# Weight slabs placed behind the solver's blocks, norm rows behind V's, and a DRAM zero fill in long rows

## The chip, the cores and the metric

The kernel runs on the 8 cores of one Trainium2 chip, each core on one batch element, with the same program and no exchange between cores. The metric is the device time of the slowest core in microseconds (us).

## What is computed

Two layers of a decoder trunk, over 2048 tokens of width 1024 for each batch element. Abridged from the reference:

```python
def hybrid_layer(x, ...):
    proj = x @ w_in                                   # 1024 -> 3608 columns
    q, k, v = silu(causal_short_conv(proj[qkv]))      # delta-rule group, 4 heads of 128, chunks of 64
    o_dn = gated_delta_rule_chunked(l2norm(q), l2norm(k), v, g, beta)
    o_dn = head_rms_norm(o_dn) * silu(dn_z)
    o_gla = gla_chunked(gq, gk, gv, log_f)            # 4 heads, keys of 64, values of 128
    o_gla = head_rms_norm(o_gla) * silu(g_z)
    y = concat(o_dn, o_gla) @ w_out                   # 1024 -> 1024
    return layer_norm(ALPHA * x + y, ln_g, ln_b)
# in the delta rule, for each chunk and head: lower = I + strict(kk * decay); triangular_solve(lower, rhs)
for l in range(2): x = hybrid_layer(x, weights[l])
```

## The kernel before

**Units of work.** A chunk is 128 tokens; a layer has 16, the kernel 32. One loop over `it` from -5 to 32 is written out for every engine, and iteration `it` finishes chunk `it`: its state update, its gates, the output projection `out_proj` (two halves, OP0 and OP1) and the norm. Iteration `it` also makes the token-major projections of chunk it+1 (Z, VG, ZG), and the projections, convolutions and triangular inverse of a pair of chunks that come later. Chunks 16 to 31 are layer 1, so Z, VG and ZG of iteration 15, keys of 13, q of 14 and v of 15 are the first to use layer 1's weights. In layer 0 the keys are first used in iteration -3, q and the GLA keys in -2, v, Z, VG and ZG in -1, and the output projection in 0.

**The ring.** In an even iteration TensorE makes KK = k k^T (two blocks), VectorE turns it into the tile `V` and SyncE writes V's two blocks to DRAM (`vd`) and reads them back in another order as `Vq`. GpSimd inverts the 16x16 diagonal blocks of all heads at once from there ("the solver": `join_pairs`, `join(4)`, `join(8)`), in 64 partitions. SyncE writes the results `Wq` and `Xq` to `wd` and reads them back as `XY16` (called XY in the trace). In the odd iteration that follows, TensorE waits for XY16 (`xy_in`) in `l16_p` and goes from 16 to 32 to 64 with small matmuls. `wd` holds blocks of which only the diagonal is ever written, so it is filled with zeros once at the start.

**Weights.** A layer's weights are nine slabs of 1024 x 512, float32 in DRAM and bf16 in SBUF (1 MB): K_, Q_, V_, GQK_, VG_, Z_, ZG_, WO0_, WO1_. Each has one slot, which layer 1's slab overwrites, so GpSimd waits for the last matmul of layer 0 on it (`a_filled`) before `load_w`. TensorE waits for a slab before its first use (`w_loaded`). GpSimd issues them all, in one queue with the bf16 copies of x (`load_x`).

**Order.** Every engine takes its program in the order in which it is written; a wait holds all that stands behind it on that engine. On SyncE that is: parameters, the zero fill, then in each iteration the residual rows `xr`, the norm rows `lng` and `lnb` (iterations 0 and 16 alone, and in 16 only when all norms of layer 0 are done), V's blocks, the store of the finished chunk, and the solver's results. On GpSimd the solver of an even iteration stands behind the norm scales of its chunk:

```python
stepped(e.tensor_copy(out=Wq[:, 1:240:34], in_=Vq[:, 1:240:34]))
join_pairs()
if it == -2:
    load_w(0, VG_)
    load_w(0, ZG_)
...
join(4)
...
join(8)
```

Of the kernel before, what the change touches and what calls it, by code (L numbers as in the profile page):

```python
# [16 lines left out]
NCH = 16  # L17
# [30 lines left out]
K_, Q_, V_, GQK_, VG_, Z_, ZG_, WO0_, WO1_ = range(NSLAB)  # L48
# [68 lines left out]
def build(layers):  # L117
# [15 lines left out]
    lng_d = din("ln_g", [DEPTH, D])  # L133
    lnb_d = din("ln_b", [DEPTH, D])
# [3 lines left out]
    wd_d = nc.dram_tensor("wd", [2, 64, 16 * 64 + 16], F32, kind="Internal").ap()  # L138

    with contextlib.ExitStack() as st:  # L140
# [119 lines left out]
        def layer(n):  # L260
            return n // NCH
# [7 lines left out]
        def a_filled(name, it):  # L269
            k = USE["a", name, it]  # L270
            return S["a%d_filled" % (k % 2)], k // 2 + 1
# [24 lines left out]
        def xy_rows(half):  # L296
            return XY16[64 * half:64 * half + 64].rearrange("p x c h j -> p (x c h) j")

        def wd_rows(half):

            return bass.AP(wd_d.tensor, 4 * 1040 * half, [[64, 64], [8 * 1040, 16], [1, 64]])

        def sp_prog(e):
# [6 lines left out]
            params(gain[:], gain_d)  # L310
            params(convw[:].rearrange("p l n j -> p (l n j)"), conv_d)
            e.wait_ge(S["state_zero"], 1)
            for half in range(2):
                e.dma_start(out=wd_rows(half), in_=xy_rows(half)).then_inc(S["w_zero"], 16)
            for it in range(FIRST, LAST + 1):
                main, tok, pre1, pre2, keys, turn = stages(it)
                n = it
                if main:
# [4 lines left out]
                    if layer(n):  # L323
                        e.wait_ge(S["stored%d" % (n % 2)], 16 * ((n - NCH) // 2 + 1))
                    e.dma_start(out=xr[:, n % 2, :], in_=src[c * 128:(c + 1) * 128, :]).then_inc(S["xr_in%d" % (n % 2)], 16)
                if n % NCH == 0 and main:
                    l = layer(n)
                    if l:
                        e.wait_ge(S["ln_done"], NCH * l)
                    e.dma_start(out=lng[:], in_=lng_d[l].partition_broadcast(128)).then_inc(S["ln_in"], 16)  # L330
                    e.dma_start(out=lnb[:], in_=lnb_d[l].partition_broadcast(128)).then_inc(S["ln_in"], 16)
                if pre1:
                    b = it // 2 + 1
                    e.wait_ge(*emptied("i0", "KK", it))
                    e.dma_start(out=bass.AP(vd_d.tensor, 0, [[128, 128], [8 * 2064, 4], [1, 128]]),
                                in_=V[:, 0]).then_inc(S["v_out"], 16)
                    e.wait_ge(*emptied("i1", "KK", it))
                    e.dma_start(out=bass.AP(vd_d.tensor, 32 * 2064, [[128, 128], [8 * 2064, 4], [1, 128]]),
                                in_=V[:, 1]).then_inc(S["v_out"], 16)
                    e.wait_ge(S["v_out"], 32 * (b + 1))  # L340
                    e.dma_start(out=Vq[:].rearrange("q (j i) -> q j i", j=16),
                                in_=bass.AP(vd_d.tensor, 0, [[2064, 64], [128, 16], [1, 16]])).then_inc(S["vq_in"], 16)
                o = n - 1
                if 0 <= o < NU:
                    dst = x1_d if layer(o) == 0 else y_d
# [17 lines left out]
        def pool_prog(e):  # L363
# [166 lines left out]
            for it in range(FIRST, LAST + 1):  # L530
# [4 lines left out]
                if it % 2 == 0:  # L535
# [14 lines left out]
                    if pre1:  # L550
                        e.wait_ge(S["vq_in"], 16 * (b + 1))
                        stepped(e.tensor_copy(out=Wq[:, 1:240:34], in_=Vq[:, 1:240:34]))
                        join_pairs()
                        if it == -2:
                            load_w(0, VG_)
                            load_w(0, ZG_)
                        if it == 12:
                            e.wait_ge(*a_filled("PJ1", 11))
                            load_w(1, K_)
                        if it == 14:  # L560
                            e.wait_ge(*a_filled("Z", 14))
                            load_w(1, Z_)
                        join(4)
                        if it == 14:
                            e.wait_ge(*a_filled("VG", 14))
                            load_w(1, VG_)
                        join(8)
                        e.tensor_copy(out=Xq[:], in_=q_ap(Wq, 256, 0, [[1, 16], [16, 16]])).then_inc(S["sol_ready"], 1)
                else:
# [24 lines left out]
                        tt(sqs[:], kT[:], kT[:], ALU.mult).then_inc(S["sqk_ready"], 1)  # L594
                    if it > FIRST:
                        load_x(it + 7)
                    if it == -3:
                        load_w(0, V_)
                        load_w(0, Z_)
                    if it == -1:  # L600
                        e.wait_ge(S["xy_in"], 32)
                        load_w(0, WO0_)
                        load_w(0, WO1_)
                    if it == 13:
                        e.wait_ge(*a_filled("PJ3", 12))
                        load_w(1, Q_)
                        load_w(1, GQK_)
                    if it == 15:
                        e.wait_ge(*a_filled("ZG", 14))
                        load_w(1, ZG_)  # L610
                    if pre2:
                        halo_out("PJ2", it)
# [26 lines left out]
                    if it == 15:  # L639
                        e.wait_ge(*a_filled("OP0", 15))  # L640
                        load_w(1, WO0_)
                        e.wait_ge(*a_filled("OP1", 15))
                        load_w(1, WO1_)

        def pe_prog(e):
            def mm(out, lhsT, rhs, start=True, stop=True):
# [902 lines left out]
```

## Time and profile before

| | us |
|---|---|
| median of 3 runs | 1236.53 |
| lowest, highest | 1230.17, 1239.81 |
| the profiled execution | 1236.66 |
| its span on the slowest core (4) | 1235.1 |
| spans of the 8 cores | 1206.9 to 1235.1 |
| TensorE busy | 992.3 (80%) |
| VectorE busy | 616.6 (50%) |
| ScalarE busy | 539.6 (44%) |
| GpSimd busy | 502.6 (41%) |

All rows are from the slowest core. Times in them are us from the start of its span, durations in us unless marked ns. Busy shares are means over the whole span; iteration -1 lies at about 54 to 122 us, iteration 12 at 536 to 564, iteration 16 at 695 to 724.

### The profile page before, as it was taken

The page shows a single profiled execution, that of the slowest core. Times are in us where ns is not written, and L with a number is a line of the kernel's source. Part 1 is how long each engine was busy: PE and PEld are TensorE (multiplying, and loading weights), DVE is VectorE, ACT ScalarE, POOL GpSimd, SP SyncE. Part 2 cuts the span into 40 slices and gives each one's busy share as a digit, 9 for nine tenths or more (in the row PEclk, how much of TensorE's full clock was granted, in tenths as well). Part 3 has the DMA queues.
Part 4 walks back from the last instruction along what each step waited for, and adds up shares of the span by engine and source line. Part 5 has one row for each costly group of instructions (what it writes and reads, how often), then busy time and mean ns, then how long its engine had stood idle before and what let it go on. Part 6 is the DMA issues. An engine that isn't in the chain of part 4 may idle for free.

```text
span 1235.1 us, 34420 instructions; the slowest of 8 cores (1206.9 to 1235.1 us)
## 1 busy us (share of the span) xinstructions
PE 992.3 (80%) x12159; PEld 723.7 (59%) x12240; DVE 616.6 (50%) x1227; ACT 539.6 (44%) x1459; POOL 502.6 (41%) x1031
## 2 busy tenths in 40 slices
PE   3727889898988888897887967899898989888773
PEld 2615566666766666665655645566666766675541
DVE  2401555546464645556265453555646463655544
ACT  1402536363545445363442632636363544436241
POOL 4260442618162533527236243361717162442511
PEclk9868989999999999899798997999999998999886
DMA  7967131312113131315829443131312212131310
GB/s 102 160 98 123 29 83 33 95 30 74 36 45 78 44 83 47 83 29 106 131 54 171 66 90 83 46 83 29 83 45 65 48 42 70 38 75 38 74 35 35
DMA packets 136388, 85.76 MB, mean 69 GB/s; under 512 B 88448, under 2 KB 123424, under 8 KB 136224
## 3 DMA queue, kind: packets, MB, share of 16 engines
q1 hardware_dynamic: 112688, 56.17, 17.8%
q0 software_dynamic: 23536, 27.38, 15.7%
q8 instruction: 105, 1.72, 0.6%
q14 instruction: 59, 0.48, 0.1%
HBM read 83.13 MB, written 27.79 MB: 90 GB/s over the span
## 4 chain that ended last, share of the span: by engine, by line
PE 43%; issue 14%; POOL 13%; DMA 12%; ACT 12%; DVE 4%; SPq 1%; POOLq 0%; ACTq 0%; DVEq 0%
PE A L647 26%; PE I L647 12%; POOL s L365 8%; DMA XY<-wd 5%; DMA wd<-Xq 3%; ACT ET L1056 3%; ACT L1056 3%; ACT gA L1056 2%; DVE xr L1254 2%; DMA vd<-V 2%; DMA w<-w_in 1%; PE RO L647 1%; ACT oT L1056 1%; PE TB L647 1%; ACT og L1056 1%
## 5 line engine op out<-in xcount | busy, mean ns | idle before, releaser
L647 PE MATMUL A<-xT,w 128*128 128x256 bf16 (+1 forms) x2176 | 285.8, 288 | 39.3 <-DMA w<-w_in 13.8
L647 PEld LDWEIGHTS A<-xT,w 128*128 128x128 bf16 (+1 forms) x2176 | 213.4, 102 | 85.6 <-issue 47.0
L647 PE MATMUL A<-w,xT 128*128 128x512 bf16 x689 | 174.0, 395 | 14.7 <-issue 7.0
L647 PE MATMUL A<-w,oT 128*128 128x512 bf16 x510 | 120.9, 386 | 6.8 <-ACT zG L1056 2.7
L647 PEld LDWEIGHTS A<-w,xT 128*128 128x128 bf16 x768 | 72.4, 101 | 83.7 <-issue 18.3
L647 PE MATMUL A<-raw,dgw 128*128 128x256 f32 x768 | 119.3, 298 | 2.6 <-issue 0.7
L647 PEld LDWEIGHTS A<-raw,dgw 128*128 128x128 f32 x768 | 100.9, 192 | 9.9 <-issue 4.4
L365 POOL TENSOR_TENSOR rs<-vv,mhalf 128x4 f32<-128x4 f32 x64 | 89.2, 1393 | 9.2
L1496 DVE TENSOR_TENSOR_SCAN gB<-keep,gA 128x512 f32<-128x512 bf16 x16 | 19.7, 1230 | 145.3 <-ACT gA L1056 145.3
L1254 DVE SCALAR_TENSOR_TENSOR xr<-xr,A 128x512 f32<-128x512 f32 x64 | 43.5, 679 | 96.7 <-PE A L647 96.7
L1056 ACT ACTIVATE raw<-A 128x512 fp32r<-128x512 f32 x48 | 29.6, 618 | 140.9 <-PE A L647 140.9
L647 PEld LDWEIGHTS A<-w,oT 128*128 128x128 bf16 x512 | 48.2, 99 | 70.3 <-issue 22.9
L456 POOL CAST halo<-raw 128x6 fp32r<-128x6 f32 x96 | 18.5, 193 | 163.2 <-DVE raw L1261 106.2
L365 POOL TENSOR_TENSOR g<-sp,nA 128x8 f32<-128x8 f32 (+1 forms) x32 | 5.8, 202 | 188.4 <-ACT sp L1056 188.4
L1261 DVE CAST raw<-A 128x512 fp32r<-128x512 f32 x48 | 33.2, 691 | 62.4 <-PE A L647 62.3
L1056 ACT ACT_TABLE_LOAD x34 | 43.6, 1283 | 46.7 <-PE A L647 32.6
L647 PE MATMUL TB<-ones_bf,sqs 128*128 128x1 bf16 x256 | 10.9, 163 | 64.8 <-POOL sqs L365 64.8
L365 POOL TENSOR_TENSOR s<-s 64x256 f32<-64x256 f32 (+1 forms) x96 | 46.4, 483 | 14.1 <-POOL s L365 0.4
L1056 ACT ACTIVATE oT<-TB,gain 128x512 bf16<-128x512 bf16 x64 | 40.4, 685 | 24.5 <-PE TB L795 24.5
L647 PEld LDWEIGHTS TB<-ones_bf,sqs 128*128 128x128 bf16 x256 | 8.9, 97 | 67.8 <-issue 67.7
L1344 DVE BATCH_NORM_STATS2 bn<-xr 128x6 f32<-128x512 f32 x64 | 44.4, 694 | 7.3 <-DVE xr L1254 0.9
L1254 DVE SCALAR_TENSOR_TENSOR xr<-xr,rstd,lnb 128x1024 f32<-128x1024 f32 x32 | 45.4, 1419 | 3.7 <-DVE xr L1254 0.5
(182 smaller groups left out, 2119.7 us busy)
## 6 DMA issues: line engine op xcount, KB each, us to landing
xr<-x SPq DMA_DIRECT2D x32, 512.0 KB, 5.4
w<-w_in POOLq DMA_DIRECT2D x14, 1024.0 KB, 15.8
xa<-x POOLq DMA_DIRECT2D x32, 256.0 KB, 4.4
vd<-V SPq DMA_DIRECT2D x32, 256.0 KB, 2.6
XY<-wd SPq DMA_DIRECT2D x32, 256.0 KB, 5.1
x<-xr SPq DMA_DIRECT2D x16, 512.0 KB, 3.2
y<-xr SPq DMA_DIRECT2D x16, 512.0 KB, 3.0
w<-w_out POOLq DMA_DIRECT2D x4, 1024.0 KB, 14.5
```

The source lines that it names most:

```text
L365: return e.tensor_tensor(out=out, in0=in0, in1=in1, op=op)
L456: e.tensor_copy(out=halo[:, 2 * kind + k], in_=raw[:, u % 2, :, 257:260]).then_inc(S["halo_kept"], 1)
L647: return e.matmul(out, lhsT=lhsT, rhs=rhs, start=start, stop=stop)
L1056: return e.activation(out=out, in_=in_, func=func, **kw)
L1254: return e.scalar_tensor_tensor(out=out, in0=in0, scalar=sc, in1=in1, op0=op0, op1=op1)
L1261: e.tensor_copy(out=raw[:, u % 2, :, 4:260], in_=h2(a_bank(name, it)[:, :])).then_inc(a_sem(name, it, "read"), 1)
L1344: e.bn_stats(out=bn[:, half, :], in_=z).then_inc(S["bn_ready"], 1)
L1496: e.tensor_tensor_scan(out=gB[:], data0=keep[:], data1=gA[:], initial=0.0, op0=ALU.mult, op1=ALU.add).then_inc(S["gcum_ready"], 1)
```

## The change

Four things move; no arithmetic does.

- The zero fill of `wd` is written as 128 rows of 1024 elements and 128 rows of 16, where it was 2 x 1024 pieces of 64 elements.
- `lng` and `lnb` are fetched behind V's blocks and Vq of iterations 0 and 16, with the wait for `ln_done`, where they stood ahead of them.
- Layer 0: V_ and Z_ go from iteration -3 into the solver of -2 (Z_ first); VG_ and ZG_ go from there to iteration -1, behind the wait for `xy_in` and ahead of WO0_ and WO1_.
- Layer 1: K_ from the solver of 12 to iteration 11; Q_ and GQK_ from 13 into the solver of 12; VG_ from the solver of 14 to iteration 15, ahead of ZG_; WO1_ from the end of 15 into the solver of 16. V_ (13), Z_ (solver of 14), ZG_ (15) and WO0_ (end of 15) stay.

```diff
--- before.py
+++ after.py
@@ -310,8 +310,9 @@
             params(gain[:], gain_d)
             params(convw[:].rearrange("p l n j -> p (l n j)"), conv_d)
             e.wait_ge(S["state_zero"], 1)
-            for half in range(2):
-                e.dma_start(out=wd_rows(half), in_=xy_rows(half)).then_inc(S["w_zero"], 16)
+            zeros = XY16[:].rearrange("p x c h j -> p (x c h j)")
+            e.dma_start(out=bass.AP(wd_d.tensor, 0, [[1040, 128], [1, 1024]]), in_=zeros).then_inc(S["w_zero"], 16)
+            e.dma_start(out=bass.AP(wd_d.tensor, 1024, [[1040, 128], [1, 16]]), in_=zeros[:, 0:16]).then_inc(S["w_zero"], 16)
             for it in range(FIRST, LAST + 1):
                 main, tok, pre1, pre2, keys, turn = stages(it)
                 n = it
@@ -323,12 +324,6 @@
                     if layer(n):
                         e.wait_ge(S["stored%d" % (n % 2)], 16 * ((n - NCH) // 2 + 1))
                     e.dma_start(out=xr[:, n % 2, :], in_=src[c * 128:(c + 1) * 128, :]).then_inc(S["xr_in%d" % (n % 2)], 16)
-                if n % NCH == 0 and main:
-                    l = layer(n)
-                    if l:
-                        e.wait_ge(S["ln_done"], NCH * l)
-                    e.dma_start(out=lng[:], in_=lng_d[l].partition_broadcast(128)).then_inc(S["ln_in"], 16)
-                    e.dma_start(out=lnb[:], in_=lnb_d[l].partition_broadcast(128)).then_inc(S["ln_in"], 16)
                 if pre1:
                     b = it // 2 + 1
                     e.wait_ge(*emptied("i0", "KK", it))
@@ -340,6 +335,12 @@
                     e.wait_ge(S["v_out"], 32 * (b + 1))
                     e.dma_start(out=Vq[:].rearrange("q (j i) -> q j i", j=16),
                                 in_=bass.AP(vd_d.tensor, 0, [[2064, 64], [128, 16], [1, 16]])).then_inc(S["vq_in"], 16)
+                if n % NCH == 0 and main:
+                    l = layer(n)
+                    if l:
+                        e.wait_ge(S["ln_done"], NCH * l)
+                    e.dma_start(out=lng[:], in_=lng_d[l].partition_broadcast(128)).then_inc(S["ln_in"], 16)
+                    e.dma_start(out=lnb[:], in_=lnb_d[l].partition_broadcast(128)).then_inc(S["ln_in"], 16)
                 o = n - 1
                 if 0 <= o < NU:
                     dst = x1_d if layer(o) == 0 else y_d
@@ -552,18 +553,18 @@
                         stepped(e.tensor_copy(out=Wq[:, 1:240:34], in_=Vq[:, 1:240:34]))
                         join_pairs()
                         if it == -2:
-                            load_w(0, VG_)
-                            load_w(0, ZG_)
+                            load_w(0, Z_)
+                            load_w(0, V_)
                         if it == 12:
-                            e.wait_ge(*a_filled("PJ1", 11))
-                            load_w(1, K_)
+                            e.wait_ge(*a_filled("PJ3", 12))
+                            load_w(1, Q_)
+                            load_w(1, GQK_)
+                        if it == 16:
+                            load_w(1, WO1_)
                         if it == 14:
                             e.wait_ge(*a_filled("Z", 14))
                             load_w(1, Z_)
                         join(4)
-                        if it == 14:
-                            e.wait_ge(*a_filled("VG", 14))
-                            load_w(1, VG_)
                         join(8)
                         e.tensor_copy(out=Xq[:], in_=q_ap(Wq, 256, 0, [[1, 16], [16, 16]])).then_inc(S["sol_ready"], 1)
                 else:
@@ -594,19 +595,18 @@
                         tt(sqs[:], kT[:], kT[:], ALU.mult).then_inc(S["sqk_ready"], 1)
                     if it > FIRST:
                         load_x(it + 7)
-                    if it == -3:
-                        load_w(0, V_)
-                        load_w(0, Z_)
                     if it == -1:
                         e.wait_ge(S["xy_in"], 32)
+                        load_w(0, VG_)
+                        load_w(0, ZG_)
                         load_w(0, WO0_)
                         load_w(0, WO1_)
-                    if it == 13:
-                        e.wait_ge(*a_filled("PJ3", 12))
-                        load_w(1, Q_)
-                        load_w(1, GQK_)
+                    if it == 11:
+                        e.wait_ge(*a_filled("PJ1", 11))
+                        load_w(1, K_)
                     if it == 15:
                         e.wait_ge(*a_filled("ZG", 14))
+                        load_w(1, VG_)
                         load_w(1, ZG_)
                     if pre2:
                         halo_out("PJ2", it)
@@ -640,7 +640,6 @@
                         e.wait_ge(*a_filled("OP0", 15))
                         load_w(1, WO0_)
                         e.wait_ge(*a_filled("OP1", 15))
-                        load_w(1, WO1_)
 
         def pe_prog(e):
             def mm(out, lhsT, rhs, start=True, stop=True):
```

GpSimd, iterations -3 to -2: `sqs<-kT` is the sum of k's squares of iteration -3, `g8` to `elast` the decay terms behind it. Before:

```order
L365 TENSOR_TENSOR sqs<-kT 128x1024
L376 DMA xa<-x 128x1024
L383 DMA w<-w_in 128x8x512 x2
L365 TENSOR_TENSOR g8<-sp16,nA 128x8
L365 TENSOR_TENSOR g3<-sp16,nA 128x8
```

and after:

```order
L366 TENSOR_TENSOR sqs<-kT 128x1024
L377 DMA xa<-x 128x1024
L366 TENSOR_TENSOR g8<-sp16,nA 128x8
L366 TENSOR_TENSOR g3<-sp16,nA 128x8
L366 TENSOR_TENSOR neglbr<-sp16,lnk 128x8
```

The two slab loads ahead of the decay terms are gone. GpSimd, iteration -1, behind the first solver, where the loads stand behind the wait for XY16. Before:

```order
L365 TENSOR_TENSOR sqs<-qT 128x1024
L445 CAST raw<-zero3 128x2x3 x2
L365 TENSOR_TENSOR sqs<-kT 128x1024
L376 DMA xa<-x 128x1024
L383 DMA w<-w_out 128x8x512 x2
L456 COPY halo<-raw 128x6 x2
```

and after:

```order
L366 TENSOR_TENSOR sqs<-qT 128x1024
L446 CAST raw<-zero3 128x2x3 x2
L366 TENSOR_TENSOR sqs<-kT 128x1024
L377 DMA xa<-x 128x1024
L384 DMA w<-w_in 128x8x512 x2
L384 DMA w<-w_out 128x8x512 x2
L457 COPY halo<-raw 128x6 x2
```

Four slabs stand where two stood. SyncE, iteration 16, from the store of chunk 14 to that of chunk 15. Before:

```order
L348 DMA x1<-xr 128x1024
L325 DMA xr<-x1 128x1024
L330 DMA lng<-ln_g 128x1024
L331 DMA lnb<-ln_b 128x1024
L335 DMA vd<-V 128x4x128
L338 DMA vd<-V 128x4x128
L341 DMA Vq<-vd 64x16x16
L348 DMA x1<-xr 128x1024
```

and after:

```order
L349 DMA x1<-xr 128x1024
L326 DMA xr<-x1 128x1024
L330 DMA vd<-V 128x4x128
L333 DMA vd<-V 128x4x128
L336 DMA Vq<-vd 64x16x16
L342 DMA lng<-ln_g 128x1024
L343 DMA lnb<-ln_b 128x1024
L349 DMA x1<-xr 128x1024
```

V's blocks now stand ahead of the norm rows and their wait.

## Rows read from the trace of the kernel before

**Rows 1.** The page: shares of the chain that ended last, by engine.

```profile
PE 43%; issue 14%; POOL 13%; DMA 12%; ACT 12%; DVE 4%; SPq 1%; POOLq 0%; ACTq 0%; DVEq 0%
```

**Rows 2.** SyncE's transfer issues: start us, us, queue, line, operation, tiles, count.

```profile
89.03 0.63 SPq L330 DMA_DIRECT2D lng<-ln_g  x1
...
504.41 1.31 SPq L359 DMA_DIRECT2D XY<-wd  x2
...
548.92 0.58 SPq L341 DMA_DIRECT2D Vq<-vd  x1
...
576.77 1.31 SPq L359 DMA_DIRECT2D XY<-wd  x2
...
631.04 0.58 SPq L341 DMA_DIRECT2D Vq<-vd  x1
...
714.98 0.33 SPq L330 DMA_DIRECT2D lng<-ln_g  x1
```

**Rows 3.** GpSimd in the start, by time; idle before and releaser in brackets.

```profile
34.00 1.79 POOL L383 DMA_DIRECT2D w<-w_in  x2
...
64.15 0.19 POOL L552 COPY Wq<-Vq 64x8 f32<-64x8 f32 x1 [13.27 <-DMA Vq<-vd]
...
66.68 1.84 POOL L383 DMA_DIRECT2D w<-w_in  x2 [0.54 <-POOL Wq L365]
...
78.52 0.60 POOL L568 COPY Xq<-Wq 64x256 f32<-64x256 f32 x1
```

**Rows 4.** The chain that ended last, in the start: start us, us, what.

```profile
2.87 18.45 DMA w<-w_in
...
46.77 13.13 DMA vd<-V
...
86.18 9.17 DMA XY<-wd
```

**Rows 5.** Transfer issues of the whole run; the last number is us to landing.

```profile
vd<-V SPq DMA_DIRECT2D x32, 256.0 KB, 2.6
XY<-wd SPq DMA_DIRECT2D x32, 256.0 KB, 5.1
...
wd<-XY SPq DMA_DIRECT2D x2, 256.0 KB, 15.8
```

**Rows 6.** Landings of single slabs, issued at 66.7, 96.0, 560.0 and 590.1.

```profile
w<-w_in POOLq DMA_DIRECT2D x1, 1024.0 KB, 11.8
w<-w_out POOLq DMA_DIRECT2D x1, 1024.0 KB, 13.8
w<-w_in POOLq DMA_DIRECT2D x1, 1024.0 KB, 10.5
w<-w_in POOLq DMA_DIRECT2D x1, 1024.0 KB, 25.4
```

**Rows 7.** TensorE at five places, by time.

```profile
109.92 3.03 PE L647 MATMUL A<-w,xT 128*128 128x512 bf16 x7 [3.54 <-issue]
...
570.72 3.23 PE L647 MATMUL A<-xT,w 128*128 128x256 bf16 x16 [5.95 <-DMA w<-w_in]
...
679.70 1.67 PE L647 MATMUL A<-w,xT 128*128 128x512 bf16 x7 [0.16 <-issue]
...
720.06 3.61 PE L647 MATMUL A<-w,oT 128*128 128x512 bf16 x16
...
750.69 1.19 PE L647 MATMUL I<-XY,V 32*32 32x64 f32 x64
```

**Rows 8.** One stretch of 11 us: engines' busy us, clock, DMA share, GB/s.

```profile
598.00:609.00 11.00, 10.99 (x134) 10.17 (x132) 2.91 (x9) 3.11 (x6) 0.00 (x0) 0.50 1.14 148
```

**Rows 9.** GpSimd in iterations 15 and 16, by time.

```profile
667.94 0.91 POOL L383 DMA_DIRECT2D w<-w_in  x1
...
713.72 2.05 POOL L365 TENSOR_TENSOR rs<-vv,mhalf 128x4 f32<-128x4 f32 x1
...
727.50 0.19 POOL L552 COPY Wq<-Vq 64x8 f32<-64x8 f32 x1 [11.16 <-DMA Vq<-vd]
```

## The prediction

> **What bounds the kernel now.** I read first the shares of the chain that ended last [rows 1]. TensorE has 43%, and the rest is split between "issue", GpSimd, transfers and ScalarE: no engine is the bound. The chain goes round a ring, once for two iterations: V's blocks go to DRAM, GpSimd solves them, the result goes back to DRAM and comes in as XY16, TensorE works from there to the next V. Whatever delays one link of this ring delays the end by as much, unless TensorE was late there anyway. Then I read the starts of SyncE's transfers by time [rows 2]: from an XY issue to the next Vq issue it is 44.5 us in the middle of layer 0 (504.41 to 548.92), but 54.3 us in the pair where three slabs are in flight (576.77 to 631.04). So the places to price are those where the ring is longer than usual: the start, iterations 13 to 16, and there the links that a slab touches.
>
> **The start, V_ and Z_ off the V block.** GpSimd issues V_ and Z_ at 34.0 [rows 3]. V's second block goes out at 46.77 and lands 13.13 us later [rows 4], where the median is 2.6 [rows 5]; GpSimd sits idle 13.27 us for Vq. With the two slabs issued in the solver, 10.5 us of this goes, and some of Vq's own time; I take 11. What could still be moving are Q_ and GQK_, issued when K_ has landed (2.87 + 18.45 = 21.3). Three slabs took 25.4 us [rows 6], and these two have had over 22 us by 46.8, so at most 2 or 3 us of the 11 stay. The solver itself is unchanged: it holds two issues now (66.68, 1.84 us) and holds two after. From the solver's start to its Xq it is 14.4 us, so V_ and Z_ are in flight just as VG_ and ZG_ are now, and the write of Wq and Xq meets the same traffic. Z_ is issued 2.5 us into the solver and lands 11.8 us later, before the solver ends; V_ follows it by some 5 us and TensorE wants it after the sum of q's squares, which GpSimd makes after the solver. I price both at 0.
>
> **The start, norm rows.** lng and lnb (1 MB together) are issued at 89.03, behind the XY read, which takes 9.17 us from 86.18 [rows 2, 4] against a median of 5.1 [rows 5]. xr stays behind XY, as in every pair. So up to 4.1 us go; I take 3.5. The rows are fetched behind V's blocks of iteration 0 instead, at least an iteration ahead of their first use, and Vq is issued ahead of them: 0.
>
> **The start, zero fill.** Two transfers of 1,024 packets of 256 bytes, 15.8 us to landing [rows 5], become 128 packets of 4 KB and 128 of 64 bytes. K_, which TensorE waits for, took 18.45 us beside them, while a lone slab took 10.5 [rows 4, 6]. Of these 8 us most belongs to the x rows ahead of K_ on its queue. Two XY reads have the same packets and take 5.1 us in all, latency included, so the fill's share of the engines is about 3 to 4 us and the new form's perhaps 1. I take -2.5, bounds 0 and -5.
>
> **The start, VG_ and ZG_ behind XY.** This is the price. GpSimd issues the first slab when XY has landed (now 95.35, the end of the chain's row [rows 4]). The first slab issued there now, WO0_, landed 13.8 us later [rows 6], at 109.8. TensorE wants VG_ at 109.92 [rows 7]. VG_ takes WO0_'s place with three behind it instead of one: no slack, and I take a wait of 1.5 us. ZG_ is wanted some 9 us later and lands about 5 us after VG_. WO0_ and WO1_ become third and fourth; at 25.4/3 = 8.5 us a slab the train ends 34 us after XY, before out_proj of iteration 0 but across instructions that TensorE fetches by transfer; 0.5 for that. Start in all: -11 -3.5 -2.5 +1.5 +0.5 = **-15 us**.
>
> **K_, Q_ and GQK_ of layer 1.** TensorE waits 5.95 us for K_ at 570.72 [rows 7]. That wait gives back almost nothing: XY is issued at 576.77 [rows 2] and TensorE would reach the XY wait sooner and stand there. K_ moves to iteration 11 and runs beside TensorE's part of the ring (+0.5); the solver of iteration 12 then holds two issues for one (0.92 us each, half of the 1.84 [rows 3]), so +1. Its wait for PJ3 of 12 is for a bank filled before the solver starts: 0. Sum **+1.5 us**. Iteration 13 then has one slab instead of three. The ring there is 9.8 us longer than usual (54.3 - 44.5), and for 11 us of it TensorE ran at clock 0.50, the 1.2 GHz level, with the transfer engines fully busy [rows 8]. Part of that loss is the clock, which TensorE may lose all the same when it stands before the XY read. I take half: **-5 us**, bounds 0 and -9.
>
> **Z_, VG_, ZG_ of layer 1.** The solver of iteration 14 holds one issue fewer, and the XY read behind it meets no slab: **-2 us**, bounds -1 and -4. VG_ is now issued where ZG_ was, 667.94 [rows 9]; 11.8 us later is 679.7, and TensorE wants VG_ at 679.70 [rows 7]. With ring and XY earlier by 2 it is late by 1 to 3, and two slabs run beside the 32 and 64 steps in place of one: **+2.5 us**, bounds 0 and +7.
>
> **Iteration 16.** Now SyncE waits for the last norm of layer 0 before lng (714.98 [rows 2]), and V's blocks stand behind it; GpSimd idles 11.16 us for Vq until 727.50 [rows 9]. Its last work before is over at 715.8, so the solver starts 11 us earlier. But WO1_ is now issued inside this solver, at 716 + 3 = 719, with lng, lnb and the store of x1 (1.5 MB) issued at about 715. At 10.5 to 13.8 us it lands at 730 to 733. TensorE wants it at about 722, behind OP0 (the 3.61 us at 720.06 are OP0 and OP1 [rows 7]). So TensorE stands 8 to 11 us, restarts slowly (the 16 matmuls behind the 5.95 us wait took 3.23 us [rows 7]), ends OP1 near 736 and needs some 13 us from there to the XY wait (from the matmuls of K_ at 570.72 to 584, which is XY's issue at 576.77 plus 7 for issue and landing). It comes to L16P at 749 or so, where it is now at 750.69 [rows 7]. The solver's lead is eaten: **-1.5 us**, bounds -11 and +3. The row decides for a slow slab here. The Trainium skill (DMA: Bandwidth & Descriptors, Anatomy of one DMA) puts a transfer issued by GpSimd at 2.0 us plus its bytes over 436 GB/s, an estimate of 4.4 us for a slab of 1 MB; the rows measure 10.5 and more. By that page WO1_ would be there at 723.5 and the sum would be some 8 us lower; it is the second rival.
>
> **Sum**: -15 + 1.5 - 5 - 2 + 2.5 - 1.5 = -19.5 us. The profiled execution took 1236.66 us (span 1235.1), the median of the runs shown is 1236.53, the same. 1236.66 - 19.5 = 1217.2: **1217 us**.
>
> **Rivals.** *Slabs share the engines* and don't land in order. Against it: the first of a pair landed at 11.8 and 13.8, where sharing would give both 17. For it: nothing of four in one train is in the trace. Then VG_ lands not 14 but up to 34 us after XY, TensorE stands 20 us in iteration -1 in place of 1.5, and 5 more in iteration 15: 1217 + 24 = 1241 us, slower than now. It decides from the point where VG_ lands 33 us after XY. Chance 0.08, half of it over 1% slower when the cold restart is added.
> *WO1_ is in time*, as it lands in 5 us or OP1 isn't what the ring waits for: then iteration 16 keeps 9 to 11 of its 11 us: 1217 - 9 = 1208 us. For it: XY's lead may cover part of the wait. Against it: every row of a slab says 10.5 or more. Chance 0.17.
> *The trains cost what the train of iteration 13 cost.* The loss there (9.8 us, clock 0.50) moves to the four slabs behind XY in iteration -1, or V's blocks still land late beside Q_ and GQK_, and iteration 13 gives nothing. That is 9 us less: 1226 us. Rows 8 speak for it, and that the train of four is the longest in the kernel. Chance 0.2.
> The forecast keeps 0.55.
>
> **Numbers.** About 1% (12.4 us) is what a measurement of this kernel can tell from no change. Faster by over 1% needs 1224.2: nearly all of the forecast, all of the second rival and little of the third, 0.72. Slower by over 1%: 0.04. Within: 0.24. The range takes the second rival with the bound of the fill at the low end, 1204, and the third with iteration 15's bound at the high end, 1233.
>
> **What would show it.** V's second block out at about 44 and landed within 4 us; the first solver from about 50; the XY read of iteration -1 within 6 us; L16P of iteration -1 near 79. A wait for w at VG of iteration -1 and of 15 of 1 to 3 us each; no wait for K_; a wait of 8 us or more before OP1 of iteration 16 and TensorE, no longer Vq, as what the ring waits for there. The forecast is wrong if V's blocks still land late, if VG_ lands over 18 us after XY, or if OP1 doesn't wait.

## The result and the profile after

The changed kernel takes 1225.81 us (median of 15 runs), the kernel before 1231.69 in the same runs: ratio 0.9947, 95% interval 0.9926 to 0.9968. The forecast of 1217 us is a ratio of 0.984. It is faster, by a third of what was forecast. In some executions of either kernel the cores of one die run several per cent longer at a lower granted clock; the ratios, the intervals and the means over cores below leave these out. The profiled executions, 1236.66 us before and 1222.88 after, are 13.8 us apart and show more than the medians do; the reason is below.

The page of the changed kernel, the chain that ended last, by engine and by line. It answers to [rows 1]:

```profile
PE 43%; issue 14%; POOL 13%; ACT 12%; DMA 12%; DVE 5%; SPq 1%; POOLq 1%; ACTq 0%; DVEq 0%
PE A L646 26%; PE I L646 11%; POOL s L366 7%; DMA w<-w_in 4%; DMA XY<-wd 4%; ACT ET L1055 3%; DMA wd<-Xq 3%; ACT L1055 2%; ACT gA L1055 2%; DVE xr L1253 2%; PE RO L646 1%; POOL sqs L366 1%; PE TB L646 1%; PE RA L646 1%; ACT og L1055 1%
```

The ring is still the bound, but slabs (`w<-w_in`) are now 4% of it. The chain in order of time (start us, us, what) says which:

```profile
2.88 17.52 DMA w<-w_in
...
45.86 4.43 DMA vd<-V
50.34 2.79 DMA Vq<-vd
...
69.83 7.13 DMA wd<-Xq
77.65 7.56 DMA XY<-wd
85.75 12.31 DMA w<-w_in
...
650.50 16.12 DMA w<-w_in
...
712.71 12.24 DMA w<-w_out
```

Beside [rows 4]: V's block lands in 4.43 us, not 13.13, and the solver starts at 53.25, not 64.15. XY takes 7.56, not 9.17. The prediction's signs were 4 us or less, about 50, and less than 6. Three new entries are slabs that TensorE stands for: VG_ in iteration -1 (85.75), VG_ of layer 1 in 15 (650.50), WO1_ in 16 (712.71). TensorE's rows for these, with K_'s first, and with Z_ and the first matmul on XY16 (L16P) of iteration -1 behind it; they answer to [rows 7]:

```profile
20.64 6.54 PE L646 MATMUL A<-xT,w 128*128 128x256 bf16 x32 [8.26 <-DMA w<-w_in]
...
70.95 3.19 PE L646 MATMUL A<-w,xT 128*128 128x512 bf16 x7 [11.92 <-DMA w<-w_in]
...
85.57 1.93 PE L646 MATMUL I<-XY,V 32*32 32x64 f32 x64 [7.96 <-DMA XY<-wd]
...
98.86 3.07 PE L646 MATMUL A<-w,xT 128*128 128x512 bf16 x7 [3.79 <-DMA w<-w_in]
...
667.25 3.19 PE L646 MATMUL A<-w,xT 128*128 128x512 bf16 x7 [4.01 <-DMA w<-w_in]
...
725.23 3.57 PE L646 MATMUL A<-w,oT 128*128 128x512 bf16 x8 [9.65 <-DMA w<-w_out]
...
741.20 1.09 PE L646 MATMUL I<-XY,V 32*32 32x64 f32 x64
```

The longest wait for a slab, 11.92 us for Z_, is not on the chain: TensorE comes out of it and still stands 7.96 us for XY. L16P of iteration -1 is at 85.57, where the prediction looked for it near 79; in the kernel before it was at 95.71. The wait for VG_ in iteration -1 cost little by itself: in the kernel before TensorE stood 3.54 us at the same place for "issue". The wait for WO1_ is 9.65 us here, as the prediction had it, and 4.9 to 8.9 on the seven other cores; no XY wait follows it at 741.20: TensorE is what the ring waits for there. The 4.01 us for VG_ of layer 1 are this core's: three others have none, four have 0.6 to 1.4. On GpSimd, iteration 16, the Vq wait of [rows 9] is gone, and the load stands in the solver:

```profile
709.90 0.33 POOL L553 COPY Wq<-Vq 64x8 f32<-64x8 f32 x1
...
712.71 1.02 POOL L384 DMA_DIRECT2D w<-w_out  x1 [0.70 <-POOL Wq L366]
```

**One core is not enough here.** The time is that of the slowest of eight cores, and a core's span scatters from run to run by 6 to 12 us (one standard deviation). The spans of the profiled execution of the changed kernel:

```profile
core 0: 1207.8 us, clock 0.937
core 1: 1198.6 us, clock 0.942
core 2: 1187.7 us, clock 0.948
core 3: 1206.1 us, clock 0.944
core 4: 1221.3 us, clock 0.938
core 5: 1216.0 us, clock 0.933
core 6: 1210.2 us, clock 0.940
core 7: 1199.3 us, clock 0.949
```

The slowest is 15.4 us above their mean of 1205.9. The mean over all cores and runs of a kernel, called the mean core here, is 1217.3 to 1218.6 us for the kernel before in the four sessions of the experiments, with the slowest core 9.8 us above it; after it is 1209.9, with the slowest 12.9 above. So the change took 8 us from the mean core, and the slowest core came down by 5 to 7 only, because it lay further above the mean; whether that wider scatter belongs to the change is not shown. The profiled execution before was a bad one (mean core 1223.3), on which every term was sized.

For each kernel I took the starts of SyncE's Vq and XY issues on all eight cores (the kind of row in [rows 2]) and their means. These are steps of the ring, in us; the columns are runs told below:

| step | control | after | kq_back | cand3 |
|---|---|---|---|---|
| start to Vq of -2 | 57.4 | 48.2 | 49.1 | 46.3 |
| Vq to XY of -2 | 24.9 | 26.1 | 25.5 | 25.8 |
| XY of -2 to Vq of 0 | 55.5 | 51.7 | 50.6 | 52.9 |
| XY of 10 to Vq of 12 | 42.9 | 46.9 | 43.2 | 43.0 |
| Vq to XY of 12 | 27.8 | 29.9 | 27.8 | 26.6 |
| XY of 12 to Vq of 14 | 48.6 | 47.5 | 46.6 | 50.1 |
| Vq to XY of 14 | 30.9 | 29.8 | 29.0 | 30.0 |
| XY of 14 to Vq of 16 | 61.9 | 49.9 | 54.4 | 48.0 |
| Vq to XY of 16 | 20.2 | 27.0 | 26.8 | 24.3 |
| XY of 16 to Vq of 18 | 44.2 | 45.9 | 46.2 | 45.6 |

Elsewhere a step from XY to Vq is 42 to 45 and one from Vq to XY 23 to 26. After against control, the first three steps give 11.8 us, the four of iterations 10 to 14 take 3.9 back, and the last three give 3.5: WO1_'s lateness shows in the last of them, which is 1.7 us longer. That is 11.4 us between these two executions, and their mean spans differ by 11.5. Over all runs it is 8, so a step's number carries a microsecond or two of its execution, and more where slabs are in flight.

### The profile page after: what moved, and what is told of

The parts are those of the page before. It is cut to its first block, busy times and chain, and to the rows that moved or that the text cites. A ratio compares the mean times of both kernels' runs of the same rounds, so it can differ in the third digit from the quotient of the medians.

```text
span 1221.3 us, 34419 instructions; the slowest of 8 cores (1187.7 to 1221.3 us)
## 1 busy us (share of the span) xinstructions
PE 992.0 (81%) x12159; PEld 724.9 (59%) x12240; DVE 618.2 (51%) x1227; ACT 539.7 (44%) x1459; POOL 502.4 (41%) x1031
## 4 chain that ended last, share of the span: by engine, by line
PE 43%; issue 14%; POOL 13%; ACT 12%; DMA 12%; DVE 5%; SPq 1%; POOLq 1%; ACTq 0%; DVEq 0%
PE A L646 26%; PE I L646 11%; POOL s L366 7%; DMA w<-w_in 4%; DMA XY<-wd 4%; ACT ET L1055 3%; DMA wd<-Xq 3%; ACT L1055 2%; ACT gA L1055 2%; DVE xr L1253 2%; PE RO L646 1%; POOL sqs L366 1%; PE TB L646 1%; PE RA L646 1%; ACT og L1055 1%
## 5 line engine op out<-in xcount | busy, mean ns | idle before, releaser
L646 PE MATMUL A<-xT,w 128*128 128x256 bf16 (+1 forms) x2176 | 283.5, 287 | 32.3 <-ACT zD L1055 12.4
L366 POOL TENSOR_TENSOR s<-s 64x256 f32<-64x256 f32 (+1 forms) x96 | 46.3, 482 | 13.8
L1055 ACT ACTIVATE oT<-TB,gain 128x512 bf16<-128x512 bf16 x64 | 40.4, 685 | 24.9 <-PE TB L794 24.9
L366 POOL TENSOR_TENSOR vv<-ssq,epsG 128x4 f32<-128x4 f32 x32 | 9.4, 295 | 91.6 <-ACT og L1055 91.6
L1253 DVE SCALAR_TENSOR_TENSOR S<-S,E,P 128x128 f32<-128x128 f32 x120 | 33.5, 342 | 26.6 <-PE P L646 26.5
```

Source lines behind the costliest of these rows:

```text
L366: return e.tensor_tensor(out=out, in0=in0, in1=in1, op=op)
L646: return e.matmul(out, lhsT=lhsT, rhs=rhs, start=start, stop=stop)
L1055: return e.activation(out=out, in_=in_, func=func, **kw)
L1253: return e.scalar_tensor_tensor(out=out, in0=in0, scalar=sc, in1=in1, op0=op0, op1=op1)
```

## The experiments

All against the kernel before in the same session; "mean core" is the change of the mean core, of which some 2 us is noise, as control shows.

| run | ratio, 95% interval | mean core, us |
|---|---|---|
| control | 0.9999, 0.9967 to 1.0031 | -2.4 |
| start_only | 0.9940, 0.9912 to 0.9968 | -10.0 |
| rest_only | 1.0030, 1.0008 to 1.0051 | +1.7 |
| wo1_back | 0.9948, 0.9925 to 0.9971 | -10.2 |
| k_early | 1.0035, 1.0003 to 1.0068 | +4.2 |
| ln16_only | 0.9947, 0.9925 to 0.9968 | -8.0 |
| start_no_slabs | 0.9988, 0.9963 to 1.0013 | -3.3 |
| cand1 | 0.9878, 0.9840 to 0.9917 | -18.8 |
| kq_back | 0.9914, 0.9879 to 0.9950 | -12.4 |
| cand1_wo1_solver | 0.9899, 0.9852 to 0.9946 | -16.2 |
| cand1_vg15 | 0.9880, 0.9846 to 0.9914 | -15.3 |
| cand2 | 0.9854, 0.9819 to 0.9890 | -18.2 |
| again_slabs | 1.0088, 1.0054 to 1.0122 | +10.6 |
| zero_only | 1.0003, 0.9982 to 1.0024 | -0.4 |
| cand3 | 0.9803, 0.9773 to 0.9833 | -22.0 |
| cand4 | 0.9848, 0.9799 to 0.9897 | -17.3 |

**The two halves.** control is the kernel before, unchanged. start_only has the hunks of `wd`, of iterations -3 to -1, and `lng` and `lnb` moved `if n == 0`; rest_only has all the others.

> The kernel before once more, run as a kernel of its own, for the spans of all its cores in many executions. Theory A (the time of the slowest core moves less than the cores do: each core's span scatters by some 10 us from run to run, and the metric is the largest of eight): its mean over cores lies near 1219, some 12 us under its slowest core, so that the change has taken 9 to 10 us from the mean core, not the 17.4 us that the two profiled executions show between them. Theory B (the profiled executions are typical, and the slowest core alone gains little): its mean over cores is 1223 as in the profile, and its slowest core only 8 to 9 us above it. Time: ratio 1.000 by both.

> The zero fill, layer 0's slabs and the norm rows of iteration 0 as in the changed kernel, all else as before. The two profiles put 12.3 us of the change before Vq of iteration 0 on the mean core. Theory A: the start carries nearly all of what the change gains, 10 to 12 us on the mean core, ratio 0.990 to 0.992. Theory B (the four slabs behind XY cool TensorE and the time is given back before the pair is over): 3 to 5 us, ratio 0.996.

> Layer 1's slabs and the norm rows of iteration 16 as in the changed kernel, the start as before. Theory A (the rest cancels: V's blocks of iteration 16 are 12 us earlier, and the slab beside TensorE's part of iteration 11, the two loads in the solver of 12, VG's wait in 15 and WO1's wait in 16 take most of it back): -5 to +2 us, ratio 0.996 to 1.002. Theory B (norm rows behind V give their 11 us and the slab moves cost under 3): -8 us, ratio 0.993.

Control: theory A, the profiled execution was a bad one; the gain of the mean core is near 8, not 9 to 10. The start carries more than the whole change, and the rest loses a little. Theory A on the mean core of both; the ratio of start_only, 0.994, lies between its theories.

**Which move loses.** k_early moves K_ alone, on the kernel before:

```diff
-                        if it == 12:          # in the solver
-                            e.wait_ge(*a_filled("PJ1", 11))
-                            load_w(1, K_)
+                    if it == 11:              # behind load_x(it + 7)
+                        e.wait_ge(*a_filled("PJ1", 11))
+                        load_w(1, K_)
```

> The kernel before with one move alone: K_ of layer 1 goes from the solver of iteration 12 to iteration 11, behind the x copy. In the kernels that have it there the mean core takes 3 to 4 us more from XY of 10 to Vq of 12, and TensorE ran at clock 0.66 for 10 us of it on the slowest core. Theory A (a slab beside TensorE's half of the ring costs it instruction waits and then clock): the step XY 10 to Vq 12 is 46 to 47 us where it is 43, the solver gets some 3 us back, ratio 1.000 to 1.003. Theory B (what costs there is something else of that kernel): that step stays at 43 and the solver's 3 us are a gain, ratio 0.997.

The step XY 10 to Vq 12 came to 50.3, Vq 12 to XY 12 to 26.4: theory A, and more than it asked. The three slabs of 13, which k_early leaves alone, then cost more too: XY 12 to Vq 14 is 51.2 for control's 48.6. kq_back takes the changed kernel and puts K_, Q_ and GQK_ back:

```diff
                         if it == 12:          # in the solver
-                            e.wait_ge(*a_filled("PJ3", 12))
-                            load_w(1, Q_)
-                            load_w(1, GQK_)
+                            e.wait_ge(*a_filled("PJ1", 11))
+                            load_w(1, K_)
...
-                    if it == 11:
-                        e.wait_ge(*a_filled("PJ1", 11))
-                        load_w(1, K_)
+                    if it == 13:
+                        e.wait_ge(*a_filled("PJ3", 12))
+                        load_w(1, Q_)
+                        load_w(1, GQK_)
```

> The changed kernel with K_, Q_ and GQK_ of layer 1 where they were (K_ in the solver of 12, Q_ and GQK_ in 13). Theory A (the moves of these three lose what the norm rows gain: K_ beside TensorE's half of 11 cost 4 us alone, two loads in the solver of 12 cost 2 us more than one): XY 10 to Vq 12 back at 43, Vq 12 to XY 12 at 28 and not 30, and 5 to 6 us less on the mean core than the changed kernel, ratio 0.989 to 0.991. Theory B (three slabs in 13 cost as much as they free in 11): Vq 14 comes later by 4, ratio 0.994.

Theory A: mean core 1204.9 against 1209.9, so the three moves cost the changed kernel 5 us. The four steps of 10 to 14 give 7.5 us back; the next one, XY 14 to Vq 16, takes 4.5 of that (54.4 for 49.9), which neither theory had: there VG_ is now late by 2.6 us on the mean of the cores. The intervals of the two ratios overlap by a little (0.9950 and 0.9926), so this run alone doesn't settle it; k_early, whose interval lies just above 1, and the next one do. again_slabs adds loads to the kernel before, at places where nothing else moves (TensorE's next wait for these slots counts them; that hunk is left out):

```diff
+                    if it == 3:
+                        e.wait_ge(*a_filled("PJ1", 3))
+                        load_w(0, K_)
+                    if it == 7:
+                        e.wait_ge(*a_filled("PJ1", 7))
+                        e.wait_ge(*a_filled("PJ3", 6))
+                        load_w(0, K_)
+                        load_w(0, Q_)
+                        load_w(0, GQK_)
```

> The kernel before, with slabs of layer 0 loaded once more into their own slots where nothing else moves: K_ in iteration 3, and K_, Q_ and GQK_ in iteration 7, each behind the x copy, after their last use and before the next. It measures what one slab and what three cost beside TensorE's half of the ring. Theory A (the cost is nearly all in the first slab: instruction waits, then a lower clock): XY 2 to Vq 4 is 47 us where it is 43, XY 6 to Vq 8 is 47 to 48. Theory B (cost goes by the number, as the prediction had it, 9.8 us for three and under 1 for one): 44 and 51 to 53.

XY 2 to Vq 4 is 48.9 where control has 43.2, XY 6 to Vq 8 is 48.9 where it has 42.8: theory A. One slab costs 5.7 us, three cost 6.1. SyncE on core 5, where the steps are 51.9, 42.7 and 54.1:

```profile
228.55 1.29 SPq L359 DMA_DIRECT2D XY<-wd  x2
...
280.41 0.58 SPq L341 DMA_DIRECT2D Vq<-vd  x1
...
305.06 1.29 SPq L359 DMA_DIRECT2D XY<-wd  x2
...
347.79 0.58 SPq L341 DMA_DIRECT2D Vq<-vd  x1
...
371.45 1.29 SPq L359 DMA_DIRECT2D XY<-wd  x2
...
425.54 0.58 SPq L341 DMA_DIRECT2D Vq<-vd  x1
```

One could think that the load holds GpSimd, and GpSimd the ring. Its rows for the load of iteration 3 speak against it: the issue takes 0.91 us, and soon behind it GpSimd stands for VectorE and ScalarE.

```profile
236.02 0.91 POOL L383 DMA_DIRECT2D w<-w_in  x1
...
239.52 0.19 POOL L456 CAST halo<-raw 128x6 fp32r<-128x6 f32 x1 [2.40 <-DVE raw L1271]
244.12 0.19 POOL L365 TENSOR_TENSOR vv<-ssq,epsG 128x4 f32<-128x4 f32 x1 [4.41 <-ACT og L1066]
```

On core 5, TensorE's part of the step, behind the XY issue of 2 (one slab), 4 (none) and 6 (three); columns are busy us (and instructions) of TensorE, its weight loads, VectorE, ScalarE, GpSimd, then clock, share of the transfer engines, GB/s:

```profile
238.00:280.00 42.00, 36.94 (x465) 26.88 (x462) 16.19 (x37) 19.11 (x47) 4.84 (x17) 0.84 0.34 64
312.00:347.00 35.00, 32.47 (x489) 24.14 (x483) 16.98 (x39) 20.21 (x49) 5.96 (x20) 1.00 0.22 54
378.00:425.00 47.00, 40.63 (x547) 29.88 (x545) 17.01 (x39) 20.70 (x50) 9.16 (x23) 0.82 0.65 119
```

The transfer share doubles from one slab to three, the clock loss does not. Over the eight cores the mean clock in these parts is 0.90 with one slab, 0.92 with three, 0.98 to 1.00 with none, and TensorE's weight loads stand 9.2, 9.5 and 4.7 to 6.6 us for "issue" (its matmuls 2.6, 3.1 and under 1). The steps of single cores go from 45 to 54 us with a slab and from 42 to 45 without, so part of the scatter between cores arises here. Why a slab that TensorE doesn't use lengthens these waits, and whether they bring the clock down, no run separates.

The price of the first slab is not the same everywhere: K_ in iteration 11 costs its step 7.4 us in k_early, 4.0 in the changed kernel and 2.6 in wo1_back.

**Iterations 14 to 16.** ln16_only moves only the norm rows of 16. wo1_back is the changed kernel with WO1_ at the end of 15.

> The kernel before with one move alone: the norm rows of iteration 16 behind V's blocks. WO0 and WO1 are issued together 8 us ahead of V's blocks, as before. Theory A (V's blocks then wait behind the two slabs in the transfer engines, 9 us and more to landing, as in wo1_back): the step XY 14 to Vq 16 falls from 62 to 58 or 59 us, -3 us in all, ratio 0.997 to 0.998. Theory B (the norm wait was the whole delay): it falls to 51, -8 to -10 us, ratio 0.992.

> The changed kernel with WO1 loaded at the end of iteration 15 behind WO0, as before, and nothing in the solver of 16. TensorE waits 6.4 to 9.7 us for WO1 in the changed kernel's trace. Theory A (that wait ends later than XY would be there, so it lengthens the ring): XY of 16 is issued 3 us sooner after Vq for want of the load in the solver, and the pair is 3 to 7 us shorter: 1219 to 1223 where the changed kernel has 1226. Theory B (TensorE would have stood before the XY read anyway): the wait moves there, gain 0 to 2 us.

ln16_only shortens XY 14 to Vq 16 to 55.6 and takes 8 us from the mean core, between the theories and nearer B: one edit worth the whole change. wo1_back keeps the time: Vq 16 comes 9 us later (step of 59.0), XY 16 follows 6 us sooner (20.7) and the next Vq 1.7 us sooner. The total is theory B's, but neither theory had said where the time goes. SyncE on core 5 shows it, V's blocks and then Vq:

```profile
704.16 0.37 SPq L330 DMA_DIRECT2D vd<-V  x1
704.76 0.37 SPq L333 DMA_DIRECT2D vd<-V  x1
715.77 0.58 SPq L336 DMA_DIRECT2D Vq<-vd  x1
```

With WO0_ and WO1_ issued together 8 us ahead, V's second block lands 11 us after its issue (7.8 to 11.3 for both blocks on all cores), as it took 13.13 behind V_ and Z_ in the start. So WO1_ has to come behind V's blocks and ahead of the solver. cand1 does that on start_only, with the norm rows of 16 behind V's blocks too:

```diff
                         norm_scale_D(c)
+                    if it == 16:
+                        e.wait_ge(*a_filled("OP1", 15))
+                        load_w(1, WO1_)
                     if main:
                         norm_scale_G(c)
...
                     if it == 15:
                         e.wait_ge(*a_filled("OP0", 15))
                         load_w(1, WO0_)
-                        e.wait_ge(*a_filled("OP1", 15))
-                        load_w(1, WO1_)
```

cand1_wo1_solver has the same load inside the solver, behind `join_pairs()`. cand1_vg15 is cand1 with VG_ ahead of ZG_ in iteration 15:

```diff
-                        if it == 14:          # in the solver
-                            e.wait_ge(*a_filled("VG", 14))
-                            load_w(1, VG_)
...
+                        load_w(1, VG_)
```

> start_only, with the norm rows of iteration 16 behind V's blocks too, and WO1 of layer 1 alone moved: to iteration 16, between the two norm scales on GpSimd, after V's blocks are on their way and ahead of the solver. All other slabs of layer 1 as before. Theory A (V's blocks free of slabs, WO1 4 us earlier than in the solver, no slab beside TensorE's part of 11): XY 14 to Vq 16 at 51 us, Vq to XY at 24 to 25, so 6 us less than start_only, ratio 0.989. Theory B (WO1 still late for TensorE, or it delays Vq): 2 us less than start_only, ratio 0.992 or 0.993.

> cand1 with WO1 in the solver of 16, as the changed kernel has it, in place of ahead of it. Theory A (TensorE waits for WO1 until after XY would be there): Vq 16 to XY 16 at 27 in place of 24, TensorE's wait at OP1 of 7 to 9 us in place of 2 to 7, together 3 to 4 us more than cand1, ratio 0.991. Theory B (the wait is hidden behind XY): +0 to +1 us.

> cand1 with VG_ of layer 1 in iteration 15 ahead of ZG_, as the changed kernel has it, in place of the solver of 14. The prediction put -2 on the lighter solver and +2.5 on VG's lateness and the second slab. Theory A: Vq 14 to XY 14 at 29.5 in place of 31, XY 14 to Vq 16 at 50 in place of 48.5, together 0 to +1 us. Theory B (a wait for a slab in TensorE's half also costs clock): XY 14 to Vq 16 at 52, +3 us.

cand1 is theory A: 8.3 us less on the mean core than start_only. WO1_ in the solver costs 1.3 of that (26.5 for 24.2 in the step, in part hidden), between its theories and within the noise. VG_ in 15: 29.4 and 51.1 for 31.2 and 48.5 in the two steps, +0.8 together as theory A had it, and +2.2 in the runs, which is the size of the noise.

Two of these runs make one more pair: cand1_wo1_solver is kq_back with VG_ of layer 1 back in the solver of 14. There VG_'s move costs more, 3.8 us on the mean core (1204.9 against 1201.1, same session), with 54.4 for 47.3 us from XY 14 to Vq 16 and 29.0 for 31.3 in the solver. And cand1_wo1_solver differs from start_only only by what the change does in iteration 16: 7.0 us less on the mean core.

**The start's small parts and the best kernel.**

start_no_slabs is start_only with the four slabs of layer 0 where the kernel before has them; zero_only is the kernel before with the new fill:

```diff
-            for half in range(2):
-                e.dma_start(out=wd_rows(half), in_=xy_rows(half)).then_inc(S["w_zero"], 16)
+            zeros = XY16[:].rearrange("p x c h j -> p (x c h j)")
+            e.dma_start(out=bass.AP(wd_d.tensor, 0, [[1040, 128], [1, 1024]]), in_=zeros).then_inc(S["w_zero"], 16)
+            e.dma_start(out=bass.AP(wd_d.tensor, 1024, [[1040, 128], [1, 16]]), in_=zeros[:, 0:16]).then_inc(S["w_zero"], 16)
```

> The kernel before with the zero fill in long rows and the norm rows of iteration 0 behind V, and no slab moved. The prediction put 2.5 and 3.5 us on these two. Theory A (the profile after shows K_ only 1 us earlier and the XY read only 1 us shorter): -1 to -2 us, ratio 0.998 to 0.999, so the slabs carry the rest of start_only's 0.994. Theory B (the prediction's sizes): -6 us, ratio 0.995.

> The kernel before with the zero fill in long rows alone. TensorE's first matmul on K_ starts at 19.2 us on the mean core in the five kernels with the old fill and at 20.5 in the nine with the new one. Theory A (the 4 KB rows hold the engines longer than the 256-byte ones, and K_ lands later): first matmul at 20.5, +1 us on the mean core, ratio 1.001. Theory B (the prediction's: fewer packets free the engines for K_): first matmul at 17 to 18, -1 to -2 us, ratio 0.998.

start_no_slabs takes 3.3 us from the mean core, and XY of -2 to Vq of 0 is 50.6 for control's 55.5: near the 3.5 forecast for the norm rows, though the interval of the ratio takes in 1. The zero fill gives nothing, and TensorE's first matmul on K_ comes at 20.4 us on the mean of the cores (20.2 to 20.9 in the kernels with the new fill), where the eight executions with the old fill, cand3 and cand4 among them, have 18.8 to 19.8: later by 1.3 us, theory A on the place, no change in the time.

cand2 is cand1 with K_ and Z_ of layer 1 ahead of the solver as well, cand3 is cand2 with the old fill, and cand4 puts what cand3 issues in 13 and 15 into or ahead of the solvers of 12 and 14:

```diff
+                    if it == 12:              # cand2: ahead of norm_scale_G(c)
+                        e.wait_ge(*a_filled("PJ1", 11))
+                        load_w(1, K_)
+                    if it == 14:
+                        e.wait_ge(*a_filled("Z", 14))
+                        load_w(1, Z_)
...
-                        if it == 12:          # in the solver
-                            e.wait_ge(*a_filled("PJ1", 11))
-                            load_w(1, K_)
-                        if it == 14:
-                            e.wait_ge(*a_filled("Z", 14))
-                            load_w(1, Z_)
```

> cand1 with K_ of 12 and Z_ of 14 also moved out of the solver, to between the two norm scales ahead of it, as WO1 is in 16. Theory A (a load inside the solver costs 3 us, ahead of it nothing, since GpSimd waits there for ScalarE): Vq 12 to XY 12 at 25 in place of 28, Vq 14 to XY 14 at 28 in place of 31, -5 us against cand1, ratio 0.984. Theory B (the slab reaches the transfer engines beside V's blocks and Vq, and holds the solver's start): both steps keep their length, 0 us against cand1.

> cand2 with the old zero fill. Theory A: K_'s first matmul 1.2 us sooner and all behind it, 1 us less on the mean core, ratio 0.984. Theory B: no difference, 0.985.

> cand3 with no slab of layer 1 beside TensorE's half of 13 and 15: Q_ and GQK_ in the solver of 12, V_ and ZG_ with VG_ in the solver of 14. Theory A (a half with a slab costs 4 us, a load in the solver 1 to 2): XY 12 to Vq 14 and XY 14 to Vq 16 at 44 to 45 in place of 48 each, the solvers 2 and 4 us longer, -2 to -4 us against cand3, ratio 0.981. Theory B (what is above 43 there is something else, or the slabs run over the XY read into TensorE's half anyway): +3 us, ratio 0.987.

cand2: Vq to XY of 12 and 14 fall by 0.8 and 1.4 us, not by 3: between the theories, and the mean core is theory B's (1199.1 against 1199.8). cand3 is the best kernel measured, 1206.15 us against 1229.72 (ratio 0.9803). Its WO1_ is still late on seven of eight cores, but by less: by 6.23 us at most, 2.7 on the mean (7.3 in the changed kernel, from 4.87 to 9.65). Core 4, TensorE:

```profile
698.44 3.06 PE L647 MATMUL A<-w,oT 128*128 128x512 bf16 x8 [4.22 <-DMA w<-w_out]
```

It is 3 us under cand2 on the mean core, more than the K_ start alone explains; the intervals of the two ratios overlap, so the old fill's part in it isn't shown. cand4 empties TensorE's halves of 13 and 15: the steps fall to 44.9 and 45.9, as said, but the solvers of 12 and 14, with two and three loads in them and the write and read of XY behind those, grow to 31.2 and 38.5. Theory B on the total.

## Why the prediction was wrong

The sum was -19.5 us and the mean core changed by -8. The sign was right, and so was the path: the change acts on the links of the ring that the prediction named. By its terms, each measured as the difference of the mean cores of the two kernels named, and good to some 2 us:

| term | forecast, us | measured, us | from |
|---|---|---|---|
| the start | -15 | -10.0 | start_only, kernel before |
| iteration 16 | -1.5 | -7.0 | cand1_wo1_solver, start_only |
| VG_ of layer 1 | +0.5 | +3.8 | kq_back, cand1_wo1_solver |
| K_, Q_, GQK_ | -3.5 | +5.0 | after, kq_back |

- **The step that failed** is "Iteration 13 then has one slab instead of three ... -5 us", with "K_ moves to iteration 11 ... (+0.5)". It priced slabs by number, from one pair on one core. The runs show a price by half: in again_slabs the first slab beside TensorE's part costs 5.7 us and the next two 0.4. The change takes two slabs out of a half that keeps one (48.6 to 47.5) and puts one into a half that had none (42.9 to 46.9); the second load in the solver of 12 costs 2.1 us, not 1. The three moves were to give 3.5 us and cost 5. This is the largest miss.
- **The 9.8 us of iteration 13** were in part that core's execution: on five of the eight cores of the same execution the step was 43.9 to 46.2 us with all three slabs, on the other three 50.3 to 54.3. The mean is 47.8, and 48.6 in control, 5.7 over a usual step.
- **The start**: V's blocks were right: the first Vq comes 9.2 us sooner, and 11.1 and 9.9 in cand3 and cand4, which keep the old fill. The norm rows were right within what the runs tell. The fill was to give 2.5 and gives 0, with K_ 1.3 us later. Z_ and V_ in the solver, priced at 0, lengthen Vq to XY by 1.2 us; on core 4 Z_ did not land before the solver ended, as the prediction had it, and TensorE stood 11.92 us for it, in time that it would have spent waiting for XY. VG_'s wait was 3.8 us for 1.5, most of it in place of an "issue" wait.
- **VG_ of layer 1**: its lighter solver was right (-1.8 and -2.2 us for -2). Its lateness, forecast at 2.5 us, cost 2.6 in cand1_vg15 and 7.1 in kq_back, at the upper bound. In the changed kernel it is late by 4.0 us on core 4 and by 1.0 on the mean of the eight.
- **Iteration 16** came out better than the forecast. WO1_ was late as described, by 7.3 us on the mean, but it ate only part of the solver's lead: from Vq of 14 to Vq of 18 it is 151.1 us in cand1_wo1_solver and 156.6 in start_only.
- **The rivals**: the third came nearest, with 1226 us. Its part that iteration 13 gives nothing came true but for a microsecond; its reasons did not, as the loss went to iteration 11 and not to -1, and V's blocks landed in time. The four slabs landed in order (VG_, the first, took 12.3 us), so the first rival is out. The second asked for WO1_ in time, or for a ring that doesn't wait for OP1, and kept 9 to 11 us in iteration 16; WO1_ was late, and yet 7.0 were kept. That 1226 is the measured time is luck: it rests on a base that was 5 us too high, and on terms that missed in both directions.
- **The base**: the profiled execution lay 5 us above the median of all runs, 1231.69. From that median the sum gives 1212.2, not 1217.2. So the bad execution hid 5 us of the miss: the time is 8.6 us above the forecast, but the change is 13.6 us smaller than the sum.

The estimate of 4.4 us for a slab of 1 MB that the prediction worked out from the Trainium skill (DMA: Bandwidth & Descriptors, Anatomy of one DMA) does not hold in this kernel: the slabs on the chain of the changed kernel took 12.2 to 17.5 us.

## What to carry over

Where a serial ring runs through several engines, price a bulk transfer by the part of the ring that it lies beside: ask what waits there, and whether a transfer of that size is in it already. Here taking the second and third slab away gave about 1 us, and adding a first cost 3 to 7. Put bulk loads behind the small transfers of the ring, where the issuing engine waits anyway. Where the metric is the slowest of several cores, size the terms on the mean of all of them, from more than one execution.

## What the runs showed of the hardware

- One slab of 1 MB in TensorE's half costs 5.7 us and three 6.1, with the mean granted clock at 0.90 and 0.92 for 0.98 to 1.00, though TensorE needs nothing from them there (again_slabs).
- Writing the zeros as 4 KB rows in place of 256-byte pieces of the same sum made a slab loaded beside them land later, by 1.3 us at TensorE's first matmul, with 2,048 packets turned into 256 (zero_only).
- With two slabs issued 7 to 8 us ahead of two 256 KB stores, the stores landed 7.8 to 12.6 us after their issue (wo1_back, ln16_only); with one slab so issued, in 2.4 to 3.7 us (the changed kernel).
